# Expert up and gate weights in wider units, and a later output copy at the pass boundary

**Profiler page.** One profiled execution on the slowest core, in us unless ns is written; L12 is line 12 of the kernel. 1 busy time (PEld: TensorE's weight loads), 2 busy tenths in 40 slices (PEclk: granted clock), 3 DMA queues, 4 the chain that ended last, 5 costly groups with the idle time before them and its releaser, 6 DMA issues.

```text
span 1506.1 us, 20748 instructions
## 1 busy us (share of the span) xinstructions
PE 1442.2 (96%) x7632; PEld 1237.9 (82%) x7633; DVE 1180.4 (78%) x948; ACT 979.2 (65%) x814; POOL 103.6 (7%) x125
## 2 busy tenths in 40 slices
PE   6998999999888999999999999999999999999997
PEld 6997999988766788788788878878878887887886
DVE  4776555437965798899799889889979988988986
ACT  5543344335873676777777677677777767767774
POOL 0411000003850000000000000000000000000000
PEclk9999999999988999999999999999999999999999
DMA  9734564563403699999899999999999999999993
GB/s 291 227 124 142 184 194 168 195 196 127 140 15 126 236 351 360 349 353 363 332 360 363 344 352 354 360 344 356 362 329 363 355 347 348 355 366 335 355 364 113
DMA packets 202975, 425.31 MB, mean 282 GB/s; under 512 B 7682, under 2 KB 52866, under 8 KB 202930
## 3 DMA queue, kind: packets, MB, share of 16 engines
q1 hardware_dynamic: 202066, 421.56, 79.2%
q0 software_dynamic: 864, 3.15, 0.6%
HBM read 423.63 MB, written 1.05 MB: 282 GB/s over the span
## 4 chain that ended last, share of the span: by engine, by line
PE 87%; ACT 4%; DVE 4%; issue 2%; POOL 2%; DMA 1%; ACTq 0%; SPq 0%; POOLq 0%; DVEq 0%
PE ps L1201 27%; PE ps L1203 26%; PE ps L1202 26%; PE ps L1418 2%; PE ps L1485 2%; DVE w_lo L322 2%; POOL work L505 2%; ACT w_hi L317 1%; ACT diag L666 1%; PE ps L1270 1%; DMA raw<-in_ev_w_in 1%; ACT xs L645 1%; ACT xT_hi L712 1%; PE ps L1432 0%; PE ps L1433 0%
## 5 line engine op out<-in xcount | busy, mean ns | idle before, releaser
L322 DVE TENSOR_TENSOR w_lo<-raw,w_hi 128x2048 fp32r<-128x2048 f32 x399 | 910.4, 2295 | 188.1 <-ACT w_hi L317 187.4
L317 ACT ACTIVATE w_hi<-raw 128x2048 fp32r<-128x2048 f32 x399 | 763.4, 1917 | 236.8 <-PE ps L1203 224.2
L1201 PE MATMUL ps<-w_hi,xT_hi 128*128 128x512 f32 (+1 forms) x960 | 373.8, 389 | 11.0 <-DVE w_lo L322 9.4
L1203 PE MATMUL ps<-w_hi,xT_lo 128*128 128x512 f32 (+1 forms) x960 | 367.9, 383 | 0.0
L1202 PE MATMUL ps<-w_lo,xT_hi 128*128 128x512 f32 (+1 forms) x960 | 367.0, 382 | 0.0
L1201 PE MATMUL ps<-w_hi,act_hi 128*128 128x512 f32 x600 | 236.7, 394 | 2.4 <-DVE act_lo L1024 1.2
L1202 PE MATMUL ps<-w_lo,act_hi 128*128 128x512 f32 x600 | 234.3, 391 | 0.0
L1203 PE MATMUL ps<-w_hi,act_lo 128*128 128x512 f32 x600 | 234.3, 390 | 0.0
L1201 PEld LDWEIGHTS ps<-w_hi,xT_hi 128*128 128x128 f32 x960 | 180.5, 188 | 47.4 <-DVE w_lo L322 12.7
L1203 PEld LDWEIGHTS ps<-w_hi,xT_lo 128*128 128x128 f32 x960 | 180.4, 188 | 36.2
L1202 PEld LDWEIGHTS ps<-w_lo,xT_hi 128*128 128x128 f32 x960 | 180.7, 188 | 33.4
(11 more groups left out here) (204 smaller groups left out, 909.9 us busy)
## 6 DMA issues: line engine op xcount, KB each, us to landing
raw<-in_od_moe_w SPq DMA_DIRECT2D x336, 1024.0 KB, 6.9
raw<-in_ev_ffn_w SPq DMA_DIRECT2D x33, 1024.0 KB, 5.3
raw<-in_ev_w_in SPq DMA_DIRECT2D x14, 1024.0 KB, 9.7
raw<-in_od_w_pw SPq DMA_DIRECT2D x12, 1024.0 KB, 5.2
raw<-in_ev_w_out SPq DMA_DIRECT2D x4, 1024.0 KB, 4.9
h<-in_x SPq DMA_DIRECT2D x2, 512.0 KB, 3.7
out<-xs SPq DMA_DIRECT2D x4, 256.0 KB, 2.1
row<-in_ev_norm_mix POOLq DMA_DIRECT2D x1, 512.0 KB, 6.8
```

What stands on the lines that cost most here:

```text
L317: act.activation(hi_unit(k), raw[:, k % RAW, :], ACT.Copy).then_inc(hi_done, 1)
L322: dve.tensor_tensor(lo_unit(k), raw[:, k % RAW, :], hi_unit(k).bitcast(F32), ALU.subtract).then_inc(lo_done, 1)
L1201: pe.matmul(into, a_hi, b_hi, start=start, stop=False)
L1203: return pe.matmul(into, a_lo, b_hi, start=False, stop=stop)
```

**Old kernel.**

| what | before |
|---|---|
| time, median of three runs (lowest to highest) | 1504.99 us (1504.95 to 1508.93) |
| span of the profiled execution | 1506.1 us |
| TensorE matmul busy | 1442.2 us, 96% of the span |
| VectorE busy | 1180.4 us, 78% |
| ScalarE busy | 979.2 us, 65% |
| TensorE busy from 512 to 1493 us | 971.29 of 981 us, at full granted clock |
| DMA share and rate from 512 to 1493 us | 0.96, 347 GB/s |
| load queue waiting for VectorE's split, 600 to 856 us | 204.2 us in 86 waits |
| expert weight loads | 336 of 1024 KB, median 6.9 us from issue to landing |
| one split of a unit | ScalarE 1917 ns, VectorE 2295 ns |
| copy of the output: high half, low half | 1.12 us, 1.28 us |

**Task.**

```python
def swiglu(h, w1, w3, w2):
    return (jax.nn.silu(h @ w1) * (h @ w3)) @ w2

def moe_swiglu(h, w_router, w1, w3, w2):
    ...
    for e in range(N_EXPERTS):
        out = out + dense_gate[:, e:e + 1] * swiglu(hf, w1[e], w3[e], w2[e])
    return out.reshape(Bsz, T, D)
```

**Modification.** For the first six chunks a unit of up or gate weights is now two row blocks by 1024 columns (two chunks side by side), four units of w1 and then four of w3; the seventh chunk keeps the old shape. Each unit remains 1 MB and twelve matmuls. Four PSUM banks now hold w1 of two chunks (0 and 1) and w3 of two chunks (2 and 3). Both Silus of a pair follow its fourth unit and both multiplications its eighth, and the transposes follow units 9, 11, 17, 19, 25, 27 and 29. In the main loop, `y_round` and `y_rest` (the output copy) move behind the split of unit 2.

```diff
--- before.py
+++ after.py
@@ -65,7 +65,10 @@
 U_PW2 = U_PW1 + N_PW1
 DENSE = U_PW2 + N_PW2
 CHUNKS = FE // 512
-PER_PASS = 4 * CHUNKS + FE // 256
+WIDE = CHUNKS // 2
+UPS = 4 * CHUNKS
+PER_PASS = UPS + FE // 256
+TURN_AT = {8 * (c // 2) + 9 + 2 * (c % 2) if c < 2 * WIDE else UPS + 1: c for c in range(CHUNKS)}
 PAIRS = FF // 256
 assert PER_PASS % RAW == 0 and U_UP % RAW == 0 and RAW % SPLIT == 0 and PER_PASS % SPLIT == 0
 TURNS = PER_PASS // RAW
@@ -322,6 +325,12 @@
             dve.tensor_tensor(lo_unit(k), raw[:, k % RAW, :], hi_unit(k).bitcast(F32),
                               ALU.subtract).then_inc(lo_done, 1)
 
+        def up_chunks(k, wide, narrow):
+
+            if k < 8 * WIDE:
+                return (2 * (k // 8), 2 * (k // 8) + 1) if k % 8 == wide else ()
+            return (CHUNKS - 1,) if k == 8 * WIDE + narrow else ()
+
         def load(sp, k, src, turn=0):
 
             if k >= RAW:
@@ -400,11 +409,14 @@
             def expert_loads(e, p):
                 e1, e3, e2 = one(od_moe_w1, e), one(od_moe_w3, e), one(od_moe_w2, e)
                 for k in range(PER_PASS):
-                    if k < 4 * CHUNKS:
-                        src = (e1 if k % 4 < 2 else e3)[k % 2 * 512:k % 2 * 512 + 512, k // 4 * 512:(k // 4 + 1) * 512]
+                    if k < 8 * WIDE:
+                        src = (e1 if k % 8 < 4 else e3)[k % 4 * 256:k % 4 * 256 + 256, k // 8 * D:(k // 8 + 1) * D]
+                        src = src.rearrange("(k p) n -> p k n", p=P)
+                    elif k < UPS:
+                        src = (e1 if k % 4 < 2 else e3)[k % 2 * 512:k % 2 * 512 + 512, 2 * WIDE * 512:FE]
                         src = src.rearrange("(k p) n -> p k n", p=P)
                     else:
-                        src = rows(e2, 2 * (k - 4 * CHUNKS), 2)
+                        src = rows(e2, 2 * (k - UPS), 2)
                     load(sp, DENSE + k, src, TURNS * p)
 
             with sp.Fori(0, E) as e:
@@ -716,8 +728,8 @@
                 if own_gather:
                     for k in range(AHEAD):
                         split_hi(act, DENSE + k, TURNS * p)
-                y_round(p)
                 if own_gather:
+                    y_round(p)
                     for r in range(2):
                         gather_hi(p + g_off, r)
                 for k in range(PER_PASS):
@@ -729,14 +741,16 @@
                         with act.Else():
                             act.nop()
                         act.nop()
-                    c = k // 4
-                    if k < 4 * CHUNKS and k % 4 == 1:
+                    if k == 0 and not own_gather:
+                        y_round(p)
+                    for c in up_chunks(k, 3, 1):
                         act.wait_ge(unit_done, PER_PASS * p + DENSE + k + 1)
                         act.wait_ge(mul_done, CHUNKS * p + (c if c >= 2 else 1))
-                        act.activation(moe_s[c % 2], ps[:, 2 * (c % 2), :], ACT.Silu).then_inc(silu_done, 1)
-                    if k % 4 == 1 and 1 <= c <= CHUNKS:
-                        act.wait_ge(act_turned, CHUNKS * p + c + 1)
-                        act.activation(act_hi[:, 512 * (c - 1):512 * c], ps[:, 4, :], ACT.Copy).then_inc(ah_done, 1)
+                        act.activation(moe_s[c % 2], ps[:, c % 2, :], ACT.Silu).then_inc(silu_done, 1)
+                    if k in TURN_AT:
+                        c = TURN_AT[k]
+                        act.wait_ge(act_turned, CHUNKS * p + c + 2)
+                        act.activation(act_hi[:, 512 * c:512 * (c + 1)], ps[:, 4, :], ACT.Copy).then_inc(ah_done, 1)
                     if not own_gather and k in (31, 35):
                         gather_hi(p + g_off + 1, (k - 31) // 4)
 
@@ -1101,8 +1115,8 @@
                 if own_gather:
                     for k in range(AHEAD):
                         split_lo(dve, DENSE + k, TURNS * p)
-                y_rest(p)
                 if own_gather:
+                    y_rest(p)
                     select(e)
                     weigh(e)
                     for r in range(2):
@@ -1116,16 +1130,18 @@
                         with dve.Else():
                             dve.nop()
                         dve.nop()
-                    c = k // 4
-                    if k % 4 == 1 and 1 <= c <= CHUNKS:
-                        dve.wait_ge(ah_done, CHUNKS * p + c)
-                        dve.tensor_tensor(act_lo[:, 512 * (c - 1):512 * c], ps[:, 4, :],
-                                          act_hi[:, 512 * (c - 1):512 * c].bitcast(F32), ALU.subtract).then_inc(al_done, 1)
-                    if k < 4 * CHUNKS and k % 4 == 3:
+                    if k == 0 and not own_gather:
+                        y_rest(p)
+                    if k in TURN_AT:
+                        c = TURN_AT[k]
+                        dve.wait_ge(ah_done, CHUNKS * p + c + 1)
+                        dve.tensor_tensor(act_lo[:, 512 * c:512 * (c + 1)], ps[:, 4, :],
+                                          act_hi[:, 512 * c:512 * (c + 1)].bitcast(F32), ALU.subtract).then_inc(al_done, 1)
+                    for c in up_chunks(k, 7, 3):
                         dve.wait_ge(unit_done, PER_PASS * p + DENSE + k + 1)
                         dve.wait_ge(silu_done, CHUNKS * p + c + 1)
                         dve.wait_ge(act_turned, CHUNKS * p + (c if c >= 2 else 1))
-                        dve.tensor_tensor(moe_p[c % 2], moe_s[c % 2], ps[:, 2 * (c % 2) + 1, :],
+                        dve.tensor_tensor(moe_p[c % 2], moe_s[c % 2], ps[:, 2 + c % 2, :],
                                           ALU.mult).then_inc(mul_done, 1)
                     if k == 4:
                         add_combined(p, 0)
@@ -1440,20 +1456,38 @@
                         gather(p + g_off, r, p + g_off)
                 pe.wait_ge(gath_lo, 2 * (p + g_off))
                 for k in range(PER_PASS):
-                    c = k // 4
-                    if k < 4 * CHUNKS:
-                        if k % 4 == 0:
-                            pe.wait_ge(mul_done, CHUNKS * p + (c if c >= 2 else 1))
+                    if k < 8 * WIDE:
+                        q, third = k // 8, k % 8 >= 4
+                        if k == 0:
+                            pe.wait_ge(mul_done, CHUNKS * p + 1)
+                        elif k % 8 == 0:
+                            pe.wait_ge(silu_done, CHUNKS * p + 2 * q)
+                        elif k % 8 == 4 and q:
+                            pe.wait_ge(mul_done, CHUNKS * p + 2 * q + 1)
+                        pe.wait_ge(lo_done, PER_PASS * p + DENSE + k + 1)
+                        for r in range(2):
+                            ch = 2 * (k % 4) + r
+                            at = slice(SLOTS * ch, SLOTS * (ch + 1))
+                            for half in range(2):
+                                wt = slice(D * r + 512 * half, D * r + 512 * (half + 1))
+                                ins = three(ps[:, 2 * third + half, :], xg_hi[:, at], xg_lo[:, at],
+                                            hi_unit(DENSE + k)[:, wt], lo_unit(DENSE + k)[:, wt], ch == 0, ch == KD - 1)
+                        ins.then_inc(unit_done, 1)
+                    elif k < UPS:
+                        if k == 8 * WIDE:
+                            pe.wait_ge(silu_done, CHUNKS * p + CHUNKS - 2)
+                        elif k == 8 * WIDE + 2:
+                            pe.wait_ge(mul_done, CHUNKS * p + CHUNKS - 1)
                         pe.wait_ge(lo_done, PER_PASS * p + DENSE + k + 1)
                         for r in range(4):
                             ch = 4 * (k % 2) + r
                             at = slice(SLOTS * ch, SLOTS * (ch + 1))
                             wt = slice(512 * r, 512 * (r + 1))
-                            ins = three(ps[:, 2 * (c % 2) + (k % 4) // 2, :], xg_hi[:, at], xg_lo[:, at],
+                            ins = three(ps[:, 2 * (k % 4 // 2), :], xg_hi[:, at], xg_lo[:, at],
                                         hi_unit(DENSE + k)[:, wt], lo_unit(DENSE + k)[:, wt], ch == 0, ch == KD - 1)
                         ins.then_inc(unit_done, 1)
                     else:
-                        j = k - 4 * CHUNKS
+                        j = k - UPS
                         if j == 0:
                             pe.wait_ge(yl_done, p + 1)
                         pe.wait_ge(al_done, CHUNKS * p + j // 2 + 2)
@@ -1471,18 +1505,16 @@
                     if k == 3:
                         combine(p, 0)
                     if k == 7:
-                        pe.wait_ge(al_done, CHUNKS * p + 2)
                         combine(p, 1)
-                    if k % 4 == 1 and 1 <= c <= CHUNKS:
-                        pe.wait_ge(mul_done, CHUNKS * p + c + 1)
-                        if c == 1:
-                            pe.wait_ge(comb_added, 2 * p + 2)
-                        elif c == 2:
+                    if k in TURN_AT:
+                        c = TURN_AT[k]
+                        pe.wait_ge(mul_done, CHUNKS * p + c + 2)
```

(5 more changed lines are left out.)

**Estimate beforehand.** TensorE was taken to set the time in the expert passes. Per pass, minus 0.4 plus 0.3 plus 0.7 made 0.6 us, about 5 us over eight passes: 1510 us predicted, range 1499 to 1515.

**After the run.** The kernel needs nearly the same time, 0.44% more.

| | before | after |
|---|---|---|
| median (lowest to highest), five runs each | 1507.49 us (1504.95 to 1508.93) | 1513.63 us (1511.82 to 1516.1) |
| ratio, 95% interval | | 1.0044 (1.0033 to 1.0055) |
| span of the profiled execution | 1506.1 us | 1514.3 us |
| one pass, middle of the loop | 124.97 us | 125.78 us |

The change makes the kernel slower by 0.44%, some 6.6 us. The length of a pass is read from the table load at its head: before, the one at 744.75 us and the one two passes on at 994.68 us; after, 747.32 and 998.87 us. The difference of 0.81 us, times eight passes, is 6.5 us.

The account below looks back on a forecast made before the run.

Parts of the forecast that it names:

- boundary wait: Pass boundary, TensorE waiting for VectorE's split: with the copy behind ScalarE's split, the wait falls only from 1.5 to about 1.1 us.
- seventh and eighth unit: Splits behind the fourth unit's Silus and table load: seventh unit 0.3 us late, eighth 0.7 us more, per pass.
- later pairs of Silus: Silu pairs after the first in a pass: they carry no table load and fit the slack, costing nothing.
- weights are not late, so longer rows bring nothing: Expert weight loads: the load queue waits for buffers, no split waits for a transfer, so longer rows in memory gain nothing.
- the strongest way to a faster kernel: Boundary: table loads run while ScalarE awaits TensorE, saving 1.2 us, fourth unit causing no wait; about 1496 us; faster given 0.20.

**Why the prediction was right, and where single terms were wrong.**

The kernel became slower by 0.44% (0.33% to 0.55%), about 6.6 us, where the prediction had 1510 us, a loss of about 5 us. (Of the 3.6 us between 1510 and the measured 1513.6 us, 2.5 us lie in the kernel before, which took 1504.99 us in three runs and 1507.49 us in five.) The direction and the main mechanism held: the Silus behind the fourth unit make the seventh and eighth late. The terms, per pass of 125 us, were mixed.

| per pass | predicted | measured |
|---|---|---|
| boundary wait | -0.4 us | -1.24 us |
| seventh and eighth unit | +1.0 us | +1.29 us |
| later pairs of Silus | 0 | +0.78 us |
| sum | +0.6 us | +0.83 us |

That the sum came so near is in part luck. The boundary gave back 0.84 us more than predicted and the later units cost 1.07 us more, and these two misses nearly cancel.

**The main cause.** With units of 1024 columns, ScalarE finds the Silu table load (1.28 us) and two Silus (1.09 us) together behind TensorE's fourth unit, all ahead of the split of the seventh. Before, one Silu and its table load stood behind the second unit, ahead of the fifth unit's split, and that was in time, also with the late copy alone (split at about 756.5 us, first used at 756.97 us). That the wide units are the loss is shown by each half alone: wide units without the late copy took 1522.4 us, 1.05% (0.87% to 1.23%) more than before, with a pass of 126.97 instead of 124.97 us; the late copy without wide units took 1501.3 us, 0.35% (0.24% to 0.45%) less, with 124.09 us. The halves, 2.00 us lost and 0.88 us gained, add up to 1.12 us, not to the 0.81 us of the whole change. With the late copy alone the first transposes of a pass wait for the addition to `h`, 0.41 us more than before; in the changed kernel they come four units later and do not wait. That it is what stands ahead of the split is shown by two edits that leave the units and all transfers as the change has them. With only ScalarE's two waits before a Silu swapped, so that the table load runs while ScalarE waits, the pass fell from 125.78 to 124.50 us and the kernel took 1504.4 us, 0.15% (0.05% to 0.25%) less than before the change. With only the second Silu of a pair put one split later, the pass was 124.60 us and the kernel took 1503.7 us, also 0.15% (0.03% to 0.28%) less. The first of these edits took away the waits for the seventh and eighth unit and left the later ones; the second took away the wait for the seventh and nearly all of the later ones, and left the eighth late. The seventh unit's split is in time behind the table load and one Silu, or behind two Silus, but not behind all three.

**That weights are not late, so longer rows bring nothing: right.** Packets fell from 202,975 to 153,823, and no split waited for an expert load in either kernel, though a load took 7.2 us to land instead of 6.9 us. The loads wait for buffers, not the engines for loads.

**That the late copy saves only 0.4 us at the boundary: wrong in size.** The prediction had the table load of ScalarE start only when TensorE has ended the pass, as it did before (744.75 us, 0.2 us after the last matmul's end), so that the third unit's split would end 1.12 us earlier and the fourth unit would wait 0.7 us. In the trace after, the load stands at 747.32 us, directly behind the previous split; the last matmul of the old pass ends at about 748.05 us. More than half of the load is thus hidden, TensorE does not wait for the third unit at all and 0.24 us for the fourth: 1.50 us became 0.24, and with the slow matmuls behind each wait 1.65 became 0.41 us. The load's place fits one reading in all the cases seen: it starts when all waits of its activation but the last are over. The copy had the wait for TensorE first of three, the split has it last of two. The prediction had named, as the strongest way to a faster kernel, that table loads run while ScalarE still waits for TensorE. That came true at the boundary but not at the Silu, whose wait for TensorE was the first of two. With the two waits ahead of the Silu swapped, the 1.28 us of idling ahead of that load vanished too. Page "Perfetto Trace Analysis" of the Trainium skill, section "Identifying Dependency Chains", says that an instruction which waits for several engines can have further waits as instructions of their own ahead of it. The three places of the load agree with that.

**That the fourth unit's Silus make the seventh unit 0.3 us late and the eighth 0.7 us more: right in kind and in sum.** Measured were 0.48 and 0.50 us. The addition to `h` (1.28 us) and the split (2.29 us) are 3.4 us on VectorE against 2.72 us for a unit, but after a wait TensorE's own unit takes 2.9 us (below), so it wanted the eighth unit later. These slower units add the rest of the 1.29 us.

**That later pairs fit the slack: wrong.** Both Silus (1.09 us) and then the rounding of a transposed chunk (0.5 us) stand ahead of the split of the fifteenth unit. VectorE had it at about 790.45 us, just when TensorE wanted it; that cost 0.06 us of waiting and 0.18 us in all with the slow matmuls behind it. The next pair makes the twenty-third and twenty-fourth late, where VectorE also makes the next expert's selection (0.48 and 0.60 us): the twenty-first to twenty-sixth, six units, took 17.05 us, against 16.45 us before (11.01 us for four and 5.44 us for two). With the second Silu moved behind the next split the same six took 16.52 us.

**What to carry to other kernels.**

Where one engine prepares data for another a fixed number of steps ahead, the slack of that split is the number to keep: here about 1.8 us behind the fourth unit. A table load and one Silu, 1.78 us from the load's start to the split's, fit into it; with a second Silu, 2.26 us, the split came 0.48 us late. Behind the twelfth unit it was about 1.4 us: two Silus and a rounding, 1.45 us, came 0.06 us late. Batching small work into pairs saved next to nothing on the engine (ScalarE was busy for 976.8 instead of 979.2 us) and doubles what stands ahead of the next split. When an activation function needs a new table, put the wait that ends last behind its other waits, so that the load runs in the idle time; and judge a kernel with waits shorter than a matmul by the starts of its matmuls or by the weight loads, not by matmul busy time, which here rose by 1 us in 250 while the kernel slowed.

**What the runs showed of the hardware that was not expected.**

**Each restart costs more than the wait.** In the kernel after, the timeline of TensorE around one wait reads:

```profile
765.31 0.39 PE L1219 MATMUL ps<-w_hi,xT_lo 128*128 128x512 f32 x1
766.02 0.50 PE L1217 MATMUL ps<-w_hi,xT_hi 128*128 128x512 f32 x1 [0.32 <-DVE w_lo L325]
766.36 0.40 PE L1218 MATMUL ps<-w_lo,xT_hi 128*128 128x512 f32 x1
766.60 0.40 PE L1219 MATMUL ps<-w_hi,xT_lo 128*128 128x512 f32 x1
```

After the wait the next start comes 0.34 us later and some further ones 0.24 us, before the spacing is 0.227 us again; the unit takes 2.85 to 2.91 us instead of 2.72 us, with the granted clock at full speed throughout. So six short waits cost 0.9 us beyond their own length, and even a wait of 0.06 us costs 0.18 us in all. With the second Silu moved one split later, the seventh unit started on time and still took 0.14 us more. The prediction left this out.

**No pause around a table load.** Every load took 1.28 us, began within 0.02 us of the instruction before it where nothing was waited for (747.30 to 747.32 us), and was followed within 0.02 us by the next activation (748.60 to 748.61 us). Two activations without a load between them overlap by about 0.1 us (one ends at 750.53 us, the next has started at 750.44 us), and that overlap is lost, so a load costs about 1.4 us in all. Page "ScalarE: Activation LUTs" of the Trainium skill, section "What ACT_TABLE_LOAD costs", gives 1283 ns for the load, which agrees, and 1380 ns of drain beside it, which these traces do not show; the measurement decides.
